# Residual tails reordered, bias rows built by TensorE, and two projections in whole float32

### What does this kernel compute?

```python
x = x + g_f[:, None, :] * swiglu(h, ffn_w_gate[l], ffn_w_up[l], ffn_w_down[l])   # stage end
kv_mod = silu(c) @ kv_mod_w + kv_mod_b
h = modulate(rmsnorm(x, kv_norm), kv_mod[:, :D], kv_mod[:, D:])
kv = h @ w_kv                                     # 1024 x 1024: keys, then values
...
s_own = einsum('bhcd,bhkd->bhck', q, k_own) * scale
s_own = where(dist_own >= 0, s_own + bias_tab[:, t5_bucket(dist_own)], NEG_INF)
```

### Which lines change?

The first modulation rows are loaded one by one, all 16 are reduced ahead of the softplus, and `x` is loaded after ten of them. The bias rows are made on all 128 partitions by eight matmuls, copied by ScalarE, and sent in one transfer. `kv_k` and `kv_v` multiply float32 chunks whole. At a residual stage's end the residual is added ahead of the low parts, the weight cuts of the last two tiles come after them, and the adding of squares is put off. The second sum of squares moves from GpSimd to VectorE. Some modulation rows move to other stages, and PE runs matmuls whose result nobody reads at the starts of six stages.

```diff
-FIRST_MODS = ((8, 4), (12, 4), (0, 4), (4, 2), (6, 1), (7, 1))
+FIRST_MODS = tuple(range(DT8, 2 * DT8)) + tuple(range(DT8))
...
-RAW_AT = {4: (0, 1), 5: (2, 3), 6: (4,), 7: (5, 6)}
+RAW_AT = {4: (0, 1), 5: (2, 3), 6: (4, 5), 7: (6,)}
...
-          Phase("lru_out", "resid", 8, "XC", (5, 5), norm="ffn0", mods=10, plain=True, **seq),
-          Phase("ffn_up0", "glu", 44, lead=4, mods=34, quiet=8, raw=4, raw_of="ffn0", raw_rhs="RA", **seq),
-          Phase("ffn_down0", "resid", 8, "F", (8, 8, 6), norm="kv", mods=20, **seq),
-          Phase("kv_k", "act", 4, lead=4, raw=4, raw_of="kv", raw_rhs="H", **seq),
-          Phase("kv_v", "vtok", 4, raw=4, raw_of="kv", raw_rhs="H", **seq),
-          Phase("q", "act", 8, "Y", **seq),
+          Phase("lru_out", "resid", 8, "XC", (5, 5), norm="ffn0", mods=4, plain=True, **seq),
+          Phase("ffn_up0", "glu", 44, lead=4, mods=40, quiet=8, raw=4, raw_of="ffn0", raw_rhs="RA", **seq),
+          Phase("ffn_down0", "resid", 8, "F", (8, 8, 6), norm="kv", mods=16, **seq),
+          Phase("kv_k", "act", 4, lead=4, raw=4, raw_of="kv", raw_rhs="HX", plain=True, **seq),
+          Phase("kv_v", "vtok", 4, raw=4, raw_of="kv", raw_rhs="HX", plain=True, **seq),
+          Phase("q", "act", 8, "Y", mods=4, **seq),
...
+        RW = place("bias_row", [P, 8, BIASW], at=hi_at)
...
+        RBB = place("rel_bias_columns", [32, 8 * P], at=m_at + 4 * BIASW + 32)
...
-            def load_first(q):
-                m, n = FIRST_MODS[q]
-                sp.dma_start(MW8[:, m:m + n, :], a["mod_w"][m:m + n].rearrange("u p n -> p u n")).then_inc(mod_first[q], 16)
+            def load_first(m):
+                sp.dma_start(MW8[:, m, :], a["mod_w"][m]).then_inc(mod_first[m], 16)
...
-            load_first(0)
-            sp.dma_start(X[:, :, META:], a["x"]).then_inc(loaded["x"], 16)
             sp.dma_start(OH[:, :], a["onehot"]).then_inc(loaded["onehot"], 16)
             sp.dma_start(RB[:, :], a["rel_bias"]).then_inc(loaded["onehot"], 16)
-            for q in range(1, len(FIRST_MODS)):
-                load_first(q)
+            for m in FIRST_MODS[:DT8 + 2]:
+                load_first(m)
+            sp.dma_start(X[:, :, META:], a["x"]).then_inc(loaded["x"], 16)
+            for m in FIRST_MODS[DT8 + 2:]:
+                load_first(m)
...
-                if p.name == "ffn_up0" and x.t in range(12, 28, 2):
-                    h = (x.t - 12) // 2
-                    sp.wait_ge(side["bias_row"], 1)
-                    sp.dma_start(bias_rows[h:h + 1], BR[h:h + 1, :].unsqueeze(1).to_broadcast([1, P, BIASW]))\
-                        .then_inc(side["bias_out"], 16)
-                if p.name == "ffn_down0" and x is p.seq[0]:
-                    sp.wait_ge(side["bias_out"], 16 * 8)
+                if p.name == "lru_y" and x is p.seq[0]:
+                    sp.wait_ge(side["bias_edge"], 1)
+                    sp.wait_ge(side["bias_row"], 8)
+                    sp.dma_start(bias_rows.rearrange("h p n -> p h n"), RW[:, :, :]).then_inc(side["bias_out"], 16)
+                if p.name == "ffn_up0" and x is p.seq[12]:
                     sp.dma_start(CS[:, :], a["consts"]).then_inc(loaded["consts"], 16)
                     sp.dma_start(X[:, :, 0:META], a["meta"]).then_inc(loaded["meta"], 16)
                     sp.dma_start(SM[0:16, EAL:EAL + 4], a["heads"]).then_inc(loaded["heads"], 16)
-                if p.name == "ffn_down0" and x is p.seq[8]:
+                if p.name == "ffn_up0" and x is p.seq[20]:
...
+            pool.wait_ge(loaded["onehot"], 32)
+            pool.tensor_copy(RBB[:, :].rearrange("b (h p) -> b h p", h=8), RB[:, :].unsqueeze(2).to_broadcast([32, 8, P]))\
+                .then_inc(side["bias_cols"], 1)
+            pool.memset(RW[:, :, SEQ:], -1e30).then_inc(side["bias_edge"], 1)
             for p in ph:
-                if p.name == "ffn_down1":
-                    pool.wait_ge(squares2, 1)
-                    add_up(squares2, 1, M, SUM2, 0, TOK, squares2_added)
...
+                                if p.plain:
+                                    pe.wait_ge(raw_hi, raw_first[p.raw_of] + k + 1)
+                                else:
+                                    pe.wait_ge(raw_lo, low_first[p.raw_of] + k + 1)
...
+            IDLE = {"ffn_up0": 4, "ffn_up1": 6, "a_cx0": 5, "ffn_up2": 7, "a_cx1": 7, "ffn_up3": 7}
+            def keep_busy(n):
+                for _ in range(n):
+                    pe.matmul(B[3][:, 0:SEQ], ONES[:, :], PV[:, 0:SEQ], start=True, stop=True)
...
+                keep_busy(IDLE.get(name, 0))
...
-                        first = i == 0 and p.raw and p.kind != "vtok" and not p.plain
+                        first = i == 0 and p.raw and p.kind != "vtok" and p.raw_of != "mix0"
                         early = first and p.raw_of in scale_no
                         if early:
-                            inside = {2: lambda: sum_up(p.raw_of, p.T if p.raw_of in SHIFT else SEQ)}
+                            inside = {4: lambda: sum_up(p.raw_of, p.T if p.raw_of in SHIFT else SEQ)}
...
+            pe.wait_ge(side["bias_cols"], 1)
+            for h in range(8):
+                if h >= 3:
+                    pe.wait_ge(side["bias_row"], h - 2)
+                pe.matmul(B[1 + h % 3][:, 0:SEQ], RBB[:, h * P:(h + 1) * P], OH[:, 0:SEQ], start=True, stop=True)\
+                    .then_inc(side["bias_sum"], 1)
+            pe.wait_ge(side["bias_row"], 8)
+            pe.wait_ge(loaded["params"], 16)
+            pe.wait_ge(loaded["x"], 16)
+            keep_busy(8)
...
                 if p.kind == "resid":
-                    cut()
+                    if t < DT8 - 2:
+                        cut()
...
+                    if t == DT8 - 1:
+                        make_high(x.g - 1 + HI_AHEAD)
+                        cut()
...
-            act.wait_ge(loaded["x"], 16)
-            for k in range(DT8):
-                act.activation(S8[:, k, META:], X[:, k, META:], ACT.Square).then_inc(squares, 1)
+            for h in range(8):
+                act.wait_ge(side["bias_sum"], h + 1)
+                act.copy(RW[:, h, 0:SEQ], B[1 + h % 3][:, 0:SEQ]).then_inc(side["bias_row"], 1)
             act.wait_ge(const_ready, 2)
             softplus(SM[:, SPT:SPT + LT], SM[:, SPW:SPW + 10], SM[:, SPW + 20:SPW + 30], SM[:, SPW + 10:SPW + 20], 1)
-            root("mix0", SEQ)
+            act.wait_ge(loaded["x"], 16)
             act.wait_ge(side["x_scale"], 1)
             for k in range(DT8):
                 act.activation(HX[:, k, META:], X[:, k, META:], ACT.Identity, scale=col(SM, GS + k)).then_inc(side["x_in"], 1)
+            for k in range(DT8):
+                act.activation(S8[:, k, META:], X[:, k, META:], ACT.Square).then_inc(squares, 1)
+            root("mix0", SEQ)
             run("lru_x")
...
                 if p.kind == "resid":
-                    for k in RAW_AT.get(t, ()):
-                        raw_low(p.norm, k, META, SEQ)
+                    if t == p.n - 1:
+                        raw_low(p.norm, t - 1, META, SEQ)
                     dve.wait_ge(chunk_done, done)
                     xr = flat(X, t, META, SEQ)
                     stt(xr, bank[s][:, 0:SEQ], col(MOD, resid_gate[p.name] + t), xr, ALU.mult, ALU.add)\
                         .then_inc(bank_free[s], 1)
+                    if t < p.n - 1:
+                        for k in RAW_AT.get(t, ()):
+                            raw_low(p.norm, k, META, SEQ)
...
+                        for k in (4, 5):
+                            add_squares(p, k)
                     add_squares(p, t - 1)
                     add_squares(p, t)
                     cut()
                     return
                 cut()
-                if p.norm and t > 1:
+                if p.norm and t > 1 and not (p.kind == "resid" and t > 4):
...
+                if p.norm == "pre0":
+                    dve.wait_ge(squares2, 2 + t)
+                    own.mark(tt(SUM2[:, :], M[:, 0, :] if t == 1 else SUM2[:, :], M[:, t, :], ALU.add))
                 if t < DT8 - 1:
                     own.wait(ins)
                 elif p.norm != "pre0":
                     ins.then_inc(squares_added, 1)
                 else:
                     own.wait(ins)
-                    dve.wait_ge(squares2_added, 1)
...
+                if name not in low_first:
+                    return
...
+            def one_plus(u, w, no):
 
                 dve.wait_ge(sp_u, no)
                 ts(w, u, 1.0, None, ALU.add).then_inc(sp_w, 1)
+            def softplus(z, u, ln, w, d, tmp, dst, no):
...
-            for m in range(DT8, MOD_FIRST):
+            for m in FIRST_MODS[:DT8]:
                 mod_tile(m)
+                if m == FIRST_MODS[1]:
+                    one_plus(SM[:, SPW:SPW + 10], SM[:, SPW + 10:SPW + 20], 1)
             dve.wait_ge(loaded["mod_b"], 16)
             mod_section(1, 1, DT8)
             c, g = SHIFT["mix0"] + 8, PCOL["norm_mix"]
```

(55 more changed lines are left out.)

### Where does the old version spend its time?

One profiled execution on the slowest core, in us unless ns is written; L12 is line 12 of the kernel. 1 busy time (PEld: TensorE's weight loads), 2 busy tenths in 40 slices (PEclk: granted clock), 3 DMA queues, 4 the chain that ended last, 5 costly groups with the idle time before them and its releaser, 6 DMA issues.

```text
span 2309.9 us, 40716 instructions
## 1 busy us (share of the span) xinstructions
PE 2190.1 (95%) x17014; PEld 2134.7 (92%) x17014; DVE 1557.5 (67%) x2555; ACT 1171.0 (51%) x1930; POOL 23.6 (1%) x32
## 2 busy tenths in 40 slices
PE   4989997989999999999999899999999999998998
PEld 3879897989989999999999899999999999998998
DVE  6867888676559597765556666487778755566663
ACT  2634445564444476535464544444766454555443
POOL 0000000000000000000000100010000000000000
PEclk8999999999999999999999999999999999999999
DMA  9868996356646565453534455646654545444654
GB/s 350 296 234 251 352 383 239 93 192 220 198 139 201 173 194 157 145 157 128 163 114 154 146 173 170 178 149 188 194 175 127 177 125 169 127 154 148 190 174 119
DMA packets 123141, 428.18 MB, mean 185 GB/s; under 512 B 14480, under 2 KB 18768, under 8 KB 122320
## 3 DMA queue, kind: packets, MB, share of 16 engines
q1 hardware_dynamic: 122960, 425.58, 56.9%
HBM read 422.87 MB, written 2.66 MB: 184 GB/s over the span
## 4 chain that ended last, share of the span: by engine, by line
PE 84%; DVE 7%; ACT 5%; DMA 4%; issue 1%; SPq 0%; DVEq 0%; ACTq 0%
PE stream L490 25%; PE stream L492 24%; PE stream L491 24%; PE stream L496 5%; ACT w_hi L863 2%; PE side L620 1%; DVE w_lo L390 1%; DMA raw<-in_ffn_down 1%; PE side L627 1%; DMA raw<-in_ffn_up 1%; DVE mod_raw L1340 1%; PE side L757 1%; DVE mod_raw_first L1340 1%; ACT L1040 1%; DMA mod_raw_first<-in_mod_w 0%
## 5 line engine op out<-in xcount | busy, mean ns | idle before, releaser
L490 PE MATMUL stream<-h_hi,w_hi 128*128 128x272 f32 (+2 forms) x3408 | 986.4, 289 | 31.6 <-DVE x_res L1400 11.5
L492 PE MATMUL stream<-h_hi,w_lo 128*128 128x272 f32 (+2 forms) x3408 | 975.4, 286 | 0.0
L491 PE MATMUL stream<-h_lo,w_hi 128*128 128x272 f32 (+2 forms) x3408 | 973.5, 286 | 0.0
L390 DVE TENSOR_TENSOR w_lo<-raw,w_hi 128x1024 fp32r<-128x1024 f32 (+1 forms) x650 | 780.8, 1207 | 171.4 <-ACT w_hi L863 169.1
L863 ACT CAST w_hi<-raw 128x1024 fp32r<-128x1024 f32 (+1 forms) x650 | 662.3, 1035 | 282.9 <-DMA raw<-in_ffn_down 103.8
L490 PEld LDWEIGHTS stream<-h_hi,w_hi 128*128 128x128 f32 x3408 | 646.0, 190 | 37.7 <-issue 30.5
L492 PEld LDWEIGHTS stream<-h_hi,w_lo 128*128 128x128 f32 x3408 | 646.1, 190 | 0.0
L491 PEld LDWEIGHTS stream<-h_lo,w_hi 128*128 128x128 f32 x3408 | 645.2, 189 | 0.6
L490 PE MATMUL stream<-f_hi,w_hi 128*128 128x256 f32 (+1 forms) x704 | 199.1, 283 | 2.2 <-DVE x_res L1400 2.2
L492 PE MATMUL stream<-f_hi,w_lo 128*128 128x256 f32 (+1 forms) x704 | 198.6, 282 | 0.0
L491 PE MATMUL stream<-f_lo,w_hi 128*128 128x256 f32 (+1 forms) x704 | 198.1, 281 | 0.0
(11 more groups left out here) (319 smaller groups left out, 2826.0 us busy)
## 6 DMA issues: line engine op xcount, KB each, us to landing
raw<-in_ffn_up SPq DMA_DIRECT2D x176, 512.0 KB, 3.6
mod_raw<-in_mod_w SPq DMA_DIRECT2D x96, 512.0 KB, 5.8
raw<-in_ffn_down SPq DMA_DIRECT2D x64, 512.0 KB, 3.6
raw<-in_a_cx SPq DMA_DIRECT2D x32, 512.0 KB, 3.9
raw<-in_up_a SPq DMA_DIRECT2D x32, 512.0 KB, 3.5
raw<-in_up_b SPq DMA_DIRECT2D x32, 512.0 KB, 3.6
raw<-in_up_c SPq DMA_DIRECT2D x32, 512.0 KB, 3.5
raw<-in_b_kq SPq DMA_DIRECT2D x32, 512.0 KB, 3.5
```

Source lines behind the costliest of these rows:

```text
L390: eng.tensor_tensor(w_lo[:, x.slot, 0:x.kb * P], raw[:, x.slot, 0:x.kb * P], w_hi[:, x.slot, 0:x.kb * P].bitcast(F32), ALU.subtract).then_ ...
L490: pe.matmul(ps, w_hi[:, x.slot, W], rhs[0][:, k, off:off + n], start=first, stop=False)
L491: pe.matmul(ps, w_hi[:, x.slot, W], rhs[1][:, k, off:off + n], start=False, stop=False)
L492: return pe.matmul(ps, w_lo[:, x.slot, W], rhs[0][:, k, off:off + n], start=False, stop=last)
```

### How fast was the old version?

| | |
|---|---|
| time, median of 3 runs | 2313.06 us (2310.41 to 2314.48) |
| profiled execution | 2312.32 us, span 2309.9 us |
| PE busy | 2190.1 us, 95% |
| PEld busy | 2134.7 us, 92% |
| DVE busy | 1557.5 us, 67% |
| ACT busy | 1171.0 us, 51% |
| share of DMA queue q1 | 56.9% |
| mean granted TensorE clock | 0.983 |

### Did it help?

Faster: a run takes 1.5% less time than it did.

The changed kernel takes 2276.8 us (2274.23 to 2281.57, 4 runs) against 2311.73 us before: 0.9849 of the time, 95% interval 0.9836 to 0.9863, or 35 us less. The profiled execution has a span of 2272.4 us, 37.5 us less than before.

What follows compares the result with a forecast made beforehand. TensorE, busy 95% of the span, was taken to bound the kernel. Terms of -10, -10.5, -2.5, +1.5, -1.5 and -2 summed to -25 us; the forecast was 2288 us, between 2274 and 2300.

Steps and rivals of the forecast that it cites:

- the other tails: Residual-tile waits behind lru_out, attn_out and ffn_down1: reordered tails give half of some 21 us back, -10.5 us.
- the sums of squares: TensorE's 4.1 us of waits for the sum of squares: asking two steps later gives 2.5 us.
- the clock: Fillers fall into waits and lift the granted clock, 0.88 to 0.94 around kv: -2 us net.
- the start: Ahead of the first stage: softplus moved behind VectorE's rows saves about 2.5 us, 1.5 us net.
- the term for the fillers: Unread matmuls at stage starts: 3 us from the lifted clock, less 1 for fillers outlasting their wait.
- The wait ahead of kv_k: TensorE's 11.5 us wait at kv_k: whole float32 chunks need no cut, so about 10 us goes.
- Whole float32 on TensorE: Key and value projections, 64 products at 0.44 us against 0.39: 3 us more, partly hidden in idle time, +1.5.
- a wait of VectorE for ScalarE: At the start, VectorE waits early while ScalarE first copies bias rows; saving of 2.5 us becomes 1.5 net.

### Why the prediction came near, and what it had wrong

The forecast was 2288 us, between 2274 and 2300, and 2276.8 us was measured. The direction and the range hold, but the sum of -25 us came out as -35 (-37.5 in the two traces), and its terms were worse than the sum. That the range held is partly luck: in the traces some 9 us that were over-sized or missed on the slow side (the other tails 3.3, the sums of squares 2.5, the query stage 3.1) stand against some 20 that were under-sized or missed on the fast side (the clock 8.2, the first feed-forward block 10.0, the start 2.3).

**The main cause.** No single part makes the 35 us; shorter waits for the last residual tile are the largest. In the two traces, which differ by 37.5 us, 17.9 us are shorter waits for the last residual tile ahead of four stages (10.7 of them ahead of kv_k), 10.2 us are shorter stretches where half clock went away (the recurrence, the second feed-forward up stage and the later layers), 10.0 us the first feed-forward block, which no longer shares its transfers with the bias rows, and 3.8 us an earlier first stage; 4.3 us are given back in the key, value and query stages. With one part undone the kernel took longer than the changed one by 13 us without the fillers (the matmuls whose result nobody reads), by 13 with the old order of the residual tails, by 6.6 with split products for the keys and values, and by 20 with the bias rows late (7 with the modulation rows put back as well). These add up to more than 35, since parts lean on each other: the late bias rows cost 20 only beside the moved modulation rows, and the old order of the tails also brings back half clock.

**The clock was mis-sized: 2 us forecast, 10.2 found.** The step that failed is the term for the fillers: 3 us for the clock that they lift, less 1 for those that outlast their wait. It was read from one stretch, around kv_k. The kernel before had some 79 us at half clock (mean clock 0.983), the changed one 18 (0.996). Behind a gap of 5 us the last feed-forward up stage (ffn_up3) ran its first 10 us at a mean clock of 0.71 with 62 records, and with seven fillers inside that same gap at 1.00 with 79; with the fillers taken out of the changed kernel it was 0.70 and 62 records, and the kernel took 2289.76 us. The page "TensorE: Matmul & The Clock Gate" of the Trainium skill, in "What's actually happening", says that an idle array is clocked at 1.2 GHz and a busy one at 2.4. The traces agree: 0.71 is a mix of the two, 1.00 the upper one. Of the 10.2 us, 8.3 stand in stretches that the kernel without these fillers gave back in full (10.3 us longer); the 1.9 of the recurrence stand behind the start of the kernel, whose eight unread matmuls no run took out. That the fillers would outlast their waits was wrong too: the gap ahead of ffn_up3 is 5.0 us with and without them.

**The late bias transfers were not in the sum at all: most of 10.0 us.** The prediction read the waits of TensorE that had a name, and the first feed-forward up stage has few of them. But it took 138.3 us, when the same stage of the next block took 129.7. In it eight transfers of bias rows, 192 KB each and each read from one partition, were on their way, with a weight chunk landing in 9.8 us behind them (6.2 in the changed kernel), and in their later part TensorE passed 146 and 123 records in 20 us, where it passes 171 unhindered. With them put back into the changed kernel, the stage went from 130.7 to 150.2 us, and the DMA engines, as busy as ever (0.96), moved 306 GB/s where they had moved 359 to 365. A packet of these rows took 0.30 us read from one partition and 0.065 us in the early transfer from 128, which by an estimate from these means makes 19.5 us of work for the 16 DMA engines out of 4.2. The page "SBUF — State Buffer" of the Trainium skill says, in "Door 1: The DMA port swizzle", that DMA bandwidth depends on how many of the ports a transfer's partitions reach. The packet times fit that, but the two forms also differ in the order in which they write, and no run here changed the partitions alone. The modulation rows matter with it: with the late transfers and the old places of the rows the kernel took 2283.69 us, against 2296.79 with the late transfers and the six more rows in the stage. In the former the up and the down stage together are 8.4 us longer than in the changed kernel, so this pair of edits accounts for most of the 10.0; what is left is not shown.

**The wait ahead of kv_k: right size, cause only partly right.** Forecast -10, found -10.7, on the ground that whole float32 needs no cuts. In the kernel before TensorE waited 11.5 us there for the last residual tile, in the changed one 0.8. With split products put back into the changed kernel the gap was 3.6 us, not 11.5; with the old order of the tails as well it was 6.3; with the old order and whole float32, 0.8. So whole float32 is enough to empty the gap from where it stands in the changed kernel, but 5.2 us of it had left by another part of the change, which no run names.

**Whole float32 on TensorE: right for the stage, from a price that was too low.** The rates read from the records, 0.44 us for a whole product against 0.39 for three split ones, gave 3 us more for 64 products, of which idle time was to hide half: 1.5. The stage took 1.2 more, 30.1 us against 28.9. But the 0.39 was read where the mean clock was 0.94; at full clock the traces show split products 0.12 us apart, 0.36 for three, which makes about 5 us more. By an estimate from these numbers some 1.9 of it were paid by the clock, since the stage before had 3.7 us at half clock and the one after none, and about as much by idle time. Putting the split back did not shorten the stage: 31.1 us, 6.8 of them at half clock.

**The other tails: over-sized.** Forecast -10.5 behind the recurrence, the attention and the second feed-forward, found 1.9, 2.1 and 3.2, 7.2 in all. That it is the order that does it holds: with the old order put back the three gaps grew by 1.5, 2.1 and 3.0 us. In that kernel's trace, 15 us longer, another 5.8 us stand in four stretches that are at half clock for 3.4 us more each (mean clock 0.993).

**The sums of squares: a misread row.** The 4.1 us of waiting were forecast to give 2.5, since the sum is asked for two steps later. They are the same 4.1 us in four places after the change. They are four waits of 1.0 us each (at 1292.3, 1500.6, 2103.1 and 2300.3 us of the trace before) at the ends of the hybrid layers' mixers and feed-forwards, where the sum is asked for outright and no later request can help.

**The start: -1.5 forecast, -3.8 found.** The forecast was 2.5 us for taking the softplus out from between the rows, less 1 for a wait of VectorE for ScalarE, which copies the bias rows first. Lines of the chain of waits of the changed kernel (start us, us), and the wait in VectorE's own timeline:

```profile
14.04 0.37 ACT bias_row L1287
...
16.39 6.87 DVE mod_raw_first L1372 x12
...
23.72 9.18 DVE mod_raw_first L1372 x16
...
32.92 0.18 DVE h_raw L1923
```

```profile
16.21 0.17 DVE L1646 TENSOR_SCALAR small<-small 128x10 f32<-128x10 f32 x1 [6.20 <-ACT small L1130]
```

The wait came, and was 6.2 us. Still the first eight rows were done at 23.2 us, against 24.8 in the kernel before, where VectorE stood waiting for rows that were loaded four at a time (6.7 and 3.4 us). Behind them the next row begins 0.5 us later instead of 2.6, since the softplus is out. So the softplus gave 2.1 us, and the wait, taken at a loss of 1, was more than made up by the rows' loads, which were not in the sum.

**What was missed on the other side.** The four modulation rows moved into the query stage lengthen it and attn_out by 3.1 us, from 60.9 to 64.1; with the rows back in their old places and the bias rows late it was 61.0, with the bias rows late alone 64.0, so it is the rows.

### What carries over to other kernels?

Read the clock row as a cost of its own: a wait that can't be shortened is still worth filling with matmuls that nobody reads, if the stage behind it starts at half clock. Compare like stages with each other, since a stage that is starved of weights by another transfer shows as a longer stretch and not as one big wait. And undo parts both alone and together: here the early bias rows made room for the moved modulation rows (20 us lost without them, 7 with the rows moved back too), and whole float32 and the new order of the tails overlap at one wait.

### What had not been expected of the hardware

TensorE can count as fully busy at either clock: 62 and 79 records in the same 10 us, with busy times of 9.93 and 10.00 us. A DMA share of 0.96 likewise tells little of the rate: 306 GB/s with transfers of a single partition among the weights, 359 without. The packet times tell it: 0.30 us for 1536 bytes from a single partition, 0.065 us in a transfer from 128.
